# Idle TensorE products in two more pauses of the routing stage of a mixture-of-experts encoder step

### Which function is being tuned?

```python
def hier_moe(xn, w_group, b_group, w_expert, b_expert, w1, w3, w2):
    ...
    lg = tf @ w_group.astype(jnp.float32) + b_group.astype(jnp.float32)
    pg = jax.nn.softmax(lg, axis=-1)
    g_idx = jnp.argmax(lg, axis=-1)
    ...
    top_v, top_i = lax.top_k(le_sel, TOP_K)
    wts = jax.nn.softmax(top_v, axis=-1) * g_p
    e_idx = g_idx[:, None] * EXPERTS_PER_GROUP + top_i
    gates = jnp.sum(jax.nn.one_hot(e_idx, N_EXPERTS, dtype=jnp.float32) * wts[..., None], axis=1).astype(t.dtype)
    y = jnp.zeros_like(t)
    for e in range(N_EXPERTS):
        hdn = jax.nn.silu(t @ w1[e]) * (t @ w3[e])
        y = y + gates[:, e:e + 1] * (hdn @ w2[e])
    return y.reshape(shp)
```

### Which lines change?

The loop of 40 idle products becomes a helper, `keep_busy`. It is called with 40 as before, with 7 after the rank products, and with 12 after the gather for the first expert. The idle products multiply a constant matrix by another (256 columns) into PSUM bank 6, which nothing reads at that time. Both layers run this code.

```diff
@@ -55,6 +55,7 @@
 WARM = 40
+WARM_RANK, WARM_SPLIT = 7, 12
...
@@ -1019,8 +1020,7 @@
             transpose_rows(2)
             logits(1)
             logits(2)
-            for _ in range(WARM):
-                nc.tensor.matmul(ps[:, 6, 0:2 * P], sums[:, 0:P], sums[:], start=True, stop=True)
+            keep_busy(WARM)
             pe.wait_ge(rt_picked, 2 * l + 1)
             for s in range(TILES + 1):
                 if s == 0:
@@ -1029,6 +1029,12 @@
                     last = nc.tensor.matmul(ps[:, BR, 128 + s * NE:192], sums[:, P:], picked[:, 0:TILES + 1 - s], start=False,
                                             stop=s == TILES)
             last.then_inc(rt_rank, 1)
+            keep_busy(WARM_RANK)
+
+        def keep_busy(n):
+
+            for _ in range(n):
+                nc.tensor.matmul(ps[:, 6, 0:2 * P], sums[:, 0:P], sums[:], start=True, stop=True)
...
@@ -1220,6 +1226,7 @@
                 last.then_inc(xT_done, 1)
 
             gather_x(0)
+            keep_busy(WARM_SPLIT)
 
             def step(e, par, m):
                 f = is_first(e)
```

### What does the profiler show before the change?

How to read it: one execution, slowest core, us unless ns; L and a number is a source line. 1 busy time by engine, 2 the same in 40 slices (tenths; PEclk the granted TensorE clock), 3 DMA queues, 4 the chain that set the end, 5 groups by cost and what they waited for, 6 DMA issues and landing times.

```text
span 1156.9 us, 13561 instructions
## 1 busy us (share of the span) xinstructions
PE 1049.8 (91%) x5117; PEld 759.9 (66%) x5117; DVE 777.7 (67%) x605; ACT 594.7 (51%) x453; POOL 66.8 (6%) x101
## 2 busy tenths in 40 slices
PE   5999999999999999999789877587989999999992
PEld 4889998796666666665566736475766666666651
DVE  4557563558888988986325544554768888888872
ACT  5336332343777777775232322223437777777750
POOL 5000000010000000000300100000030000000001
PEclk9999999978999999999899985889899999999996
DMA  9434432936999999992640003003579999999924
GB/s 354 156 120 151 162 117 91 417 147 222 382 389 380 401 393 392 403 395 79 234 134 1 35 0 146 1 1 160 204 275 352 381 385 402 388 387 401 393 89 174
DMA packets 44824, 280.27 MB, mean 242 GB/s; under 512 B 6289, under 2 KB 10673, under 8 KB 32097
## 3 DMA queue, kind: packets, MB, share of 16 engines
q1 hardware_dynamic: 33136, 240.21, 53.6%
q0 software_dynamic: 8960, 30.07, 7.7%
q10 hardware_dynamic: 2688, 9.44, 2.1%
HBM read 260.91 MB, written 19.09 MB: 242 GB/s over the span
## 4 chain that ended last, share of the span: by engine, by line
PE 87%; ACT 5%; DVE 4%; DMA 2%; issue 1%; ACTq 0%; POOL 0%; POOLq 0%; SPq 0%; DVEq 0%
PE ps L185 31%; PE ps L191 15%; PE ps L523 4%; PE ps L577 4%; PE ps L620 3%; PE ps L1796 3%; PE ps L1822 3%; PE ps L1218 2%; PE ps L583 2%; PE ps L531 2%; PE ps L1956 2%; PE ps L627 1%; PE ps L1187 1%; PE ps L1938 1%; PE ps L1012 1%
## 5 line engine op out<-in xcount | busy, mean ns | idle before, releaser
L1047 DVE TENSOR_TENSOR raw_lo<-raw,moe_wh 128x4096 fp32r<-128x4096 f32 x48 | 212.4, 4425 | 46.3 <-ACT moe_wh L1042 46.2
L1047 DVE TENSOR_TENSOR moe_wl<-moe_raw,moe_wh 128x4096 fp32r<-128x4096 f32 x48 | 212.3, 4425 | 35.1 <-ACT moe_wh L1042 35.0
L185 PE MATMUL ps<-moe_wh,moe_xh 128*72 128x512 f32 x512 | 204.7, 400 | 6.3 <-DVE moe_xl L1130 6.3
L185 PE MATMUL ps<-moe_wh,moe_xl 128*72 128x512 f32 x512 | 202.9, 396 | 0.0
L1042 ACT ACTIVATE moe_wh<-raw 128x4096 fp32r<-128x4096 f32 x48 | 173.8, 3620 | 7.6 <-PE ps L1947 3.9
L1042 ACT ACTIVATE moe_wh<-moe_raw 128x4096 fp32r<-128x4096 f32 x48 | 173.7, 3621 | 4.1 <-DMA moe_raw<-in_moe_w_dram 4.1
L185 PEld LDWEIGHTS ps<-moe_wh,moe_xh 128*72 128x72 f32 x512 | 73.2, 143 | 50.9 <-DVE moe_xl L1130 6.9
L185 PEld LDWEIGHTS ps<-moe_wh,moe_xl 128*72 128x72 f32 x512 | 73.1, 143 | 43.5 <-issue 1.1
L325 DVE TENSOR_TENSOR raw_lo<-raw,gm_wh 128x4096 fp32r<-128x4096 f32 x12 | 53.1, 4425 | 71.3 <-ACT gm_wh L319 69.1
L185 PE MATMUL ps<-moe_wh,moe_hTh 128*72 128x512 f32 x256 | 82.6, 404 | 5.1 <-DVE moe_hTl L1135 5.1
L185 PE MATMUL ps<-moe_wh,moe_hTl 128*72 128x512 f32 x256 | 81.6, 400 | 0.0
(11 more groups left out here) (356 smaller groups left out, 1569.1 us busy)
## 6 DMA issues: line engine op xcount, KB each, us to landing
raw<-in_moe_w_dram SPq DMA_DIRECT2D x48, 2048.0 KB, 11.1
moe_raw<-in_moe_w_dram SPq DMA_DIRECT2D x48, 2048.0 KB, 11.4
raw<-in_gm_w_in_dram SPq DMA_DIRECT2D x7, 2048.0 KB, 8.1
moe_yrows<-moe_rows ACTq DMA_DIRECT2D x32, 288.0 KB
raw<-in_gm_w_out_dram SPq DMA_DIRECT2D x4, 2048.0 KB, 7.3
moe_rows<-moe_xrows POOLq DMA_DIRECT2D x28, 288.0 KB, 9.7
raw<-in_gm_w_in_dram SPq DMA_DIRECT2D x2, 1024.0 KB, 11.1
at_cache<-in_cache_ckv_dram SPq DMA_DIRECT2D x2, 1024.0 KB, 10.4
```

What stands on the lines that cost most here:

```text
L185: nc.tensor.matmul(out[c], x(t, k), wh[:, k, c * 512:c * 512 + 512], start=start and k == 0 and x is xh, stop=False)
L1047: nc.vector.tensor_tensor(w_lo[slot], w_raw[slot], w_hi[hi][:].bitcast(F32), ALU.subtract).then_inc(wl_ready, 1)
```

### How long did it take before?

| | |
|---|---|
| median of 3 runs | 1155.64 us (1150.98 to 1156.69) |
| profiled execution | 1158.54 us, span 1156.9 us |
| mean granted TensorE clock | 0.949 |
| busy share: PE, DVE, ACT | 91%, 67%, 51% |
| chain that ended last: PE, ACT, DVE | 87%, 5%, 4% |

### Did it help?

About level: a run takes 0.43% less time than it did.

The change made the kernel faster by about 0.4%: 1152.61 us in the median of 20 runs (1149.73 to 1158.70) against 1157.59 us in 20 runs of the kernel before (1150.98 to 1164.43); ratio 0.9957, 95% interval 0.9937 to 0.9977. The two sets overlap widely, so a single execution of each says little about the time. It says a lot about one stretch.

The account below looks back on a forecast made before the run. The prediction took TensorE as last in the chain of waits, with the clock's fall after the first pause as what can be won: 1155.6 - 4.3 = 1151.3 us, between 1147.3 and 1156.5.

Parts of the forecast that it names:

- the pauses of 0.96 and 1.59 us: Layer 0, TensorE waiting after the rank products and after the gather; 7 fillers (0.86 us) and 12 (1.48 us) just fit.
- The price of one filler: Idle product of 256 columns in the pauses: 0.12 us, from sixteen products of 512 columns in 3.94 us; 0.25 us if the clock falls.
- The clock: Layer 0 gather: granted clock 0.67 against 1.00 in layer 1; the filled pause may hold the 2.4 GHz level.
- The cap by VectorE in layer 0: Before the next split VectorE's queue moves forward by only 3.08 us plus 0.68 us idle, leaving 3.8 us to win.
- the 5.55 us lost in layer 0: Gather 8.67 us against 5.59, first sixteen products 6.41 against 3.94: 3.08 + 2.47 us lost to the fallen clock.
- Layer 1: Lost nothing in the profiled execution; other executions may lose it there, or in neither layer.
- one loss, 4.3 us: Gain expected in the median, about one clock fall per execution, taken off 1155.6 us.
- up to 8 us: What filling the pauses in both layers could give; the size was called uncertain in both directions.
- the lowest time before, 1150.98 us: Run of the kernel before that looked like one that lost nothing in either layer.

### Why was the prediction right, and what it left out?

**The main cause.** The kernel got faster because the seven idle products close the pause of 0.98 us between the rank products and the gather. Left open, that pause was followed by a fall of TensorE's clock from 2.4 to 1.2 GHz, 1.1 to 2.1 us into the gather, in three of the six times that a trace shows it (layer 0 of one execution of the kernel before, layer 1 of another, layer 0 of the kernel with only the 12 products behind the gather); the gather then took 8.67, 9.54 and 9.57 us. Closed, it was followed by such a fall in none of ten (two layers of five executions), and the gather took 5.3 to 5.6 us. If closing it made no difference and the cases are taken as independent, the three falls among the sixteen would all hit open pauses by chance once in 28 times. The timed runs say the same: with only these seven products the ratio was 0.9972 (0.9952 to 0.9992), with only the twelve behind the gather 1.0007 (0.9986 to 1.0029), with both 0.9957 (0.9937 to 0.9977), and the unchanged kernel against itself 1.0013 (0.9985 to 1.0041). What the twelve behind the gather add isn't shown: the ratios with and without them overlap. In the traces the clock fell behind their pause, where it was left open at 2.4 GHz, once in four times (the first expert's sixteen products then took 5.49 us instead of 3.9), and with it filled never in nine.

**The bound and the pauses.** The prediction put the rank products, two pauses and the gather on the path that sets the end, and said that the fillers fit the pauses of 0.96 and 1.59 us. They did: the gather began 0.98 us after the ranks with seven products there, and the first expert's product 1.6 us after the gather with twelve. The price of one filler, forecast as 0.12 us at 2.4 GHz, was right: seven more of them took 0.85 us. They pushed the work behind them back by only 0.46 to 0.55 us, because seven had left 0.2 us of the pause free and the gather ran 0.1 us faster behind them. At 1.2 GHz a filler was forecast at 0.25 us and took 0.21 (twelve in 2.57 us).

**The clock.** It said that the gather at 8.67 us was at a fallen clock and that the filler would hold it. The stretch's granted clock went from 0.67 to 1.00. The fall came not in the pause but 2.07 us into the gather, whose other 6.6 us ran at 1.2 GHz. The Trainium skill, "TensorE: Matmul & The Clock Gate", section "Why this matters for your kernels", warns of idle gaps on TensorE that are longer than this one. Here a gap of 0.98 us was followed by a fall in half the cases, and the measurement decides. The same page, section "What's actually happening", says of the rise to the full clock at a kernel's start that it is "run-variable". The traces show this of the fall too: in layer 0 two executions of the unchanged kernel gathered in 8.67 and in 5.59 us.

**An earlier pause.** In both falls with the gather at 9.5 us TensorE had also stood idle for 0.63 to 0.65 us just before the rank products; of the four open cases without that, one fell. With that earlier pause there and the rank pause closed, none of three fell. So closing the rank pause was enough, but how often the clock falls behind an open one may hang on the pause ahead of it; six cases are too few to tell.

**The cap by VectorE in layer 0.** Of the 5.55 us lost in layer 0 the prediction gave back 3.8, because VectorE's queue would only move forward by the gather's 3.08 us and its idle 0.68. The stretch from the ranks to the second expert shrank by 3.82 us. The reason is shown too: with VectorE's small table operations moved behind that split, the stretch was 26.35 us instead of 28.07, the same as in layer 1.

**Layer 1.** The prediction said that other executions may lose there. Another execution of the unchanged kernel did: its stretch took 31.92 us against 26.36, that is 5.6 us, with no cap.

**What was left out.** The cap itself makes a new pause. TensorE finishes the second gather early and waits 3.23 us for VectorE, and in all five executions where that pause was open and over 2.6 us the clock fell there, so that the second expert's products took up to 1.6 us more (7.35 us for the first 24 of them against 5.76). So a fall saved in layer 0 is worth about 3.8 - 1.6 = 2.2 us, not 3.8. Where that pause was 1.53 us the clock fell in two of nine cases. With the pause filled as well, in one execution, neither layer lost anything there (sixteen products in 3.90 and 3.93 us), at a ratio of 0.9938 (0.9910 to 0.9966).

**The sum.** The prediction took off one loss, 4.3 us, from 1155.6 and came to 1151.3 us; measured were 1152.6, down 5.0 from 1157.6. The 4.3 us were not worked out: the prediction's own sum for a fall was 3.8 us in layer 0, and for both layers it said only that they could give up to 8 us. That the number came so near is in part luck, as the 3.8 us were too high and a fall in layer 1 costs 5.6. The base was off as well: the three runs that gave 1155.6 lay 2 us under the median of twenty. An estimate from the traces: half a fall in each layer, (2.2 + 5.6) / 2 = 3.9 us, and for the pause behind the gather a fall in one of the four cases with the gather at 2.4 GHz and the pause open, at 1.5 us, in two layers 0.8 us; together 4.7 us. The chances in it rest on six and four cases, so the fit to 5.0 shows no more than that nothing large need be missing. The reading that the lowest time before, 1150.98 us, was an execution without a loss can't be shown, because that one left no trace.

**What hid it.** Attention, whose code is the same in all, took from 256 to 263 us in the eight profiled executions. That is more than the change is worth, and 3.8 of the 4.7 us between the two profiled spans come from there.

### What carries over to other kernels?

Look for the short pauses in which TensorE waits for a small chain on another engine, and compare the products behind them with the same products elsewhere: where they take half as long again, the pause costs more than its own length. Fill it with about as many idle products as fit, then look at the next pause, since a faster stage runs into it. Judge such a change by the length of the stretch in several executions and by many timed runs, never by one pair of spans.

### What did the runs show of the hardware?

- An idle time of 0.98 us on TensorE was followed by a fall of the clock in three of six cases; the same pause in another execution, or in the other layer of the same one, wasn't. In one of the three TensorE had no other idle time near it, in two it had 0.63 to 0.65 us just before the rank products.
- The fall came 1.1 to 2.1 us after the gather's first product, with TensorE busy at that moment, and not inside the pause.
- The rest of the gather (48 products of 72 columns, each with a new 128 by 128 weight) didn't bring the clock back in 6.6 to 8.5 us, although TensorE had no idle time in it, and the start of the wide products behind it was slow too. That is why this 1 us pause cost up to 5.6 us.
- The same gather, where the clock didn't fall, kept 2.4 GHz for its whole 5.6 us.
- Twelve idle products of 256 columns straight behind the slow gather were still running when the clock came back, 2.0 us after the first of them; without them it came back 3.65 and 5.47 us into the first expert's products. That is one case against two.
